# Scan stretch of a decoder layer: decay rows spread by DMA, masks made in place, group norm applied at the projection

**Trace summary.** The page is one execution under the profiler, slowest core; times in us unless marked ns, Lnnn a source line. Parts: engine busy times, 40 slices in busy tenths (PEclk is TensorE's granted clock), DMA queues, the critical chain, the costliest instruction groups (busy, mean ns, idle before and its releaser), DMA issues.

```text
span 1512.0 us, 19529 instructions
## 1 busy us (share of the span) xinstructions
PE 1423.5 (94%) x7759; PEld 849.0 (56%) x7759; DVE 552.2 (37%) x1006; ACT 373.0 (25%) x556; POOL 64.2 (4%) x116
## 2 busy tenths in 40 slices
PE   6788978889999998999999999999999999999996
PEld 6777877777788875444444444444444444444442
DVE  5577556666666433221222212212212212212212
ACT  5466455545545432000000001001001000000101
POOL 2000000001013000000000000000000000000000
PEclk9899989999999998999999999999999999999998
DMA  6322333244476476999999999999999999999994
GB/s 206 102 94 84 95 101 104 91 137 170 170 249 248 162 310 285 404 428 429 427 427 430 428 427 428 429 428 427 428 429 429 427 429 429 428 427 429 428 427 198
DMA packets 65453, 477.36 MB, mean 316 GB/s; under 512 B 5665, under 2 KB 6817, under 8 KB 40705
## 3 DMA queue, kind: packets, MB, share of 16 engines
q1 hardware_dynamic: 64560, 473.74, 76.8%
q0 software_dynamic: 848, 3.02, 0.6%
HBM read 475.68 MB, written 1.05 MB: 315 GB/s over the span
## 4 chain that ended last, share of the span: by engine, by line
PE 76%; DVE 3%; ACT 2%; issue 1%; DMA 1%; POOL 0%; DVEq 0%; ACTq 0%
PE bank L784 30%; PE bank L794 15%; PE bank L480 12%; PE bank L808 8%; PE bank L856 5%; PE bank L836 1%; PE bank L818 1%; DVE w_lo L1255 1%; PE bank L587 1%; ACT w_hi L912 1%; DMA raw<-in_w_gate 1%; PE bank L660 0%; PE bank L827 0%; PE bank L638 0%; DMA raw<-in_w_ssm_o 0%
## 5 line engine op out<-in xcount | busy, mean ns | idle before, releaser
L784 PE MATMUL bank<-ring,xe 128*64 128x512 f32 x2048 | 448.4, 596 | 0.8 <-DVE xe L1767 0.8
L784 PEld LDWEIGHTS bank<-ring,xe 128*64 128x64 f32 x2048 | 144.6, 137 | 299.5 <-issue 298.5
L794 PE MATMUL bank<-ring,ae 128*64 128x512 f32 x1024 | 225.3, 592 | 0.0
L1255 DVE TENSOR_TENSOR w_lo<-raw,w_hi 128x2048 fp32r<-128x2048 f32 (+1 forms) x66 | 152.7, 2320 | 92.0 <-ACT w_hi L912 91.9
L480 PE MATMUL bank<-xta,w_hi 128*128 128x256 f32 x912 | 180.2, 298 | 0.2 <-issue 0.2
L1761 DVE TENSOR_TENSOR h<-bank,h 128x512 f32<-128x512 f32 x128 | 82.5, 686 | 255.6 <-PE bank L856 255.6
L1749 DVE TENSOR_SCALAR gg<-bank 128x512 f32<-128x512 f32 x32 | 22.1, 692 | 378.4 <-PE bank L784 378.4
L794 PEld LDWEIGHTS bank<-ring,ae 128*64 128x64 f32 x1024 | 73.4, 137 | 146.5 <-issue 145.8
L480 PEld LDWEIGHTS bank<-xta,w_hi 128*128 128x128 f32 x912 | 152.1, 203 | 1.1 <-issue 0.6
L808 PEld LDWEIGHTS bank<-sel,u 128*128 128x128 f32 x1024 | 126.1, 200 | 23.9 <-issue 22.7
L1196 ACT ACTIVATE gs<-gg 128x512 f32<-128x512 f32 x32 | 20.2, 630 | 462.4 <-DVE gg L1749 462.4
(11 more groups left out here) (294 smaller groups left out, 1323.2 us busy)
## 6 DMA issues: line engine op xcount, KB each, us to landing
ring<-in_w_gu SPq DMA_DIRECT2D x128, 2048.0 KB, 23.5
ring<-in_w_dn SPq DMA_DIRECT2D x64, 2048.0 KB, 22.7
raw<-in_w_in SPq DMA_DIRECT2D x24, 1024.0 KB, 5.0
raw<-in_w_ssm_o SPq DMA_DIRECT2D x8, 1024.0 KB, 5.2
raw<-in_w_gate SPq DMA_DIRECT2D x8, 1024.0 KB, 5.2
raw<-in_w_ckv SPq DMA_DIRECT2D x8, 1024.0 KB, 5.9
raw<-in_w_attn_o SPq DMA_DIRECT2D x4, 1024.0 KB, 5.0
raw<-in_w_out SPq DMA_DIRECT2D x4, 1024.0 KB, 5.3
```

What stands on the lines that cost most here:

```text
L784: res = mm(bank[b][SLOTS * n:SLOTS * n + SLOTS, :], xe[:, 2 * k + kk, :], w[:, at:at + TN], start=False, stop=k == GU_TILES - 1 and kk == ...
L794: res = mm(bank[2][SLOTS * n:SLOTS * n + SLOTS, :], ae[:, 4 * q + kk, :], ring[m % RING][:, cols], start=False, stop=q == DN_TILES - 1 and ...
L1255: V.tensor_tensor(w_lo[t % HL][:, :, 0:width], raw[t % RAW][:, :, 0:width], w_hi[t % HL][:, :, 0:width].bitcast(F32), ALU.subtract).then_i ...
```

**Old kernel.**

| | before |
|---|---|
| time, median of 3 | 1516.38 us (1514.86 to 1519.62) |
| profiled execution | 1513.88 us, span 1512.0 us |
| PE busy | 1423.5 us (94%) |
| DVE busy | 552.2 us (37%) |
| ACT busy | 373.0 us (25%) |
| POOL busy | 64.2 us (4%) |
| DMA | 477.36 MB, mean 316 GB/s |

**Computes.**

```python
a_cum = jnp.cumsum(a, axis=-1)                      # over the 128 tokens of a chunk
seg = a_cum[..., :, None] - a_cum[..., None, :]
lmat = jnp.exp(jnp.where(causal, seg, -jnp.inf))
cb = jnp.einsum('bclgn,bcsgn->bgcls', cc, bc)
y_diag = jnp.einsum('bgcls,bgrcls,bcsgrp->bclgrp', cb, lmat, xdt)
y_off = jnp.einsum('bclgn,cbgrpn,bgrcl->bclgrp', cc, prev, jnp.exp(a_cum))
y = y_diag + y_off + xs * d_skip
yf = (y * jax.nn.silu(z)).reshape(bsz, seq, SSM_GROUPS, D_INNER // SSM_GROUPS)
yf = yf * lax.rsqrt(jnp.mean(yf * yf, axis=-1, keepdims=True) + RMS_EPS)
ssm = (yf.reshape(bsz, seq, D_INNER) * norm_w) @ w_ssm_o
```

**Modification.** The running sums are also made with heads on partitions (two more matmuls in `decay`), copied to `acum_t`, stored to a DRAM scratch (4 groups, 2 chunks, 8 heads, 128 tokens), and loaded back by DMA with each row repeated on all 128 partitions, into `gm[c]`: 8 heads by 128 tokens, one load for each group and chunk. Subtraction, exponential and mask are done in place in `gm[c]`, eight heads at a time, over two stages, `gaps` and `masked`. The group norm's factor is no longer applied to the features: the projection takes unnormalised features (`yparts`), and the factor, now one value per token on its partition, scales the projection's result where it is read from PSUM. GpSimd adds the squares of four feature blocks before TensorE's sum. Stages are placed by the `x` tile in place of the `z` tile.

```diff
-        z = LAST_TILE["z", g]
+        z = LAST_TILE["x", g] + 2
-        for q in range(4):
-            put(z + 1 + q, "decays", g, q)
-            put(z + 2 + q, "y", g, q)
-        put(z + 6, "norm", g)
+        for c in range(NT):
+            put(z + c, "gaps", g, c)
+            put(z + 1 + c, "masked", g, c)
+            put(z + 2 + c, "y", g, c)
+        ready = max(z + 5, LAST_TILE["so", (g - 1, 1)]) if g else z + 5
+        put(ready, "yparts", g)
+        put(ready + 2, "norm", g)
-ORDER = ["decay", "pv", "pt", "probs", "scores", "cb", "norm", "y", "xt", "state", "decays",
+ORDER = ["decay", "pv", "pt", "probs", "scores", "cb", "yparts", "norm", "masked", "xt", "y", "state", "gaps",
...
 # TensorE
+                        res = mm(bank[4][0:SH, (c + 1) * P:(c + 2) * P], a_t[:, c, :], upto[:, :], start=False, stop=True,
+                                 skip_group_check=True)
-                    for i in range(4):
-                        head = GH * g + 4 * half + i
-                        res = mm(bank[4][:, i * P:(i + 1) * P], a_t[:, c, head:head + 1].to_broadcast([P, P]),
-                                 upto[:, :], start=i == 0, stop=True, skip_group_check=True)
...
-                    for m in range(TK):
-                        res = mm(bank[5][:, 0:T], ones[:, :], ysq[:, m, :], start=m == 0, stop=m == TK - 1)
+                    for c in range(NT):
+                        res = mm(bank[5][:, c:c + 1], ysq[:, 0, c * P:(c + 1) * P], ones[:, 0:1], start=c == 0, stop=True,
+                                 skip_group_check=True)
...
 # ScalarE
+                elif what == "gaps":
+                    g, c = arg
                     if c == 1:
+                        act.wait_ge(S("rows1_loaded"), 16 * (g + 1))
                         if g:
+                            act.wait_ge(S("y_made"), 2 * g)
+                        A_(cte[:, :, :], gm[1][:, :, :], ACT.Exp).then_inc(S("ea_made"), 1)
+                    act.wait_ge(S("gaps_made"), 2 * g + c + 1)
+                    A_(gm[c][:, :, :], gm[c][:, :, :], ACT.Exp).then_inc(S("lmat_made"), 1)
...
                     elif kind == "so" and arg[0] == 0:
+                        act.wait_ge(S("yrs_made"), 1)
                         for c in range(NT):
-                            res = A_(ssm[:, c, TN * arg[1]:TN * arg[1] + TN], bank[pb + c][:, :], ACT.Copy)
+                            res = A_(ssm[:, c, TN * arg[1]:TN * arg[1] + TN], bank[pb + c][:, :], ACT.Copy,
+                                     scale=stat[:, 16 + c:17 + c])
...
 # VectorE
+                elif what == "gaps":
+                    g, c = arg
+                    dve.wait_ge(S(f"rows{c}_loaded"), 16 * (g + 1))
+                    if c == 1:
+                        dve.wait_ge(S("ea_made"), g + 1)
+                    for i in range(GH):
+                        head = GH * g + i
+                        res = V.tensor_scalar(gm[c][:, i, :], gm[c][:, i, :], acum[:, c, head:head + 1], 0.0,
+                                              ALU.subtract, ALU.min)
+                    res.then_inc(S("gaps_made"), 1)
+                elif what == "masked":
...
+                    dve.wait_ge(S("lmat_made"), 2 * g + c + 1)
                     if c == 1:
+                        ch.done(V.tensor_tensor(cte[:, :, :], ct[:, g:g + 1, P:T].to_broadcast([P, GH, P]), cte[:, :, :],
+                                                ALU.mult))
+                    V.tensor_tensor(gm[c][:, :, :], gm[c][:, :, :], cbt[:, c, g:g + 1, :].to_broadcast([P, GH, P]),
+                                    ALU.mult).then_inc(S("gm_made"), 1)
...
-                    V.reciprocal(rs[:, :], rs[:, :]).then_inc(S("bank5_free"), 1)
+                    V.reciprocal(stat[:, cols], stat[:, cols]).then_inc(S("bank5_free"), 1)
...
-                    V.tensor_tensor(yt[:, :, :], yt[:, :, :],
-                                    rs[:, :].rearrange("p (o t) -> p o t", o=1).to_broadcast([P, TK, T]), ALU.mult
-                                    ).then_inc(S("yn_made"), 1)
...
-                            res = V.tensor_tensor(ssm[:, c, cols], bank[pb + c][:, :], ssm[:, c, cols], ALU.add)
+                            res = V.scalar_tensor_tensor(ssm[:, c, cols], bank[pb + c][:, :],
+                                                         stat[:, 16 + 2 * arg[0] + c:17 + 2 * arg[0] + c],
+                                                         ssm[:, c, cols], ALU.mult, ALU.add)
...
 # GpSimd
+            pool.wait_ge(S("acum_turned"), 1)
             for g in range(SG):
+                pool.dma_start(scratch[g, :, :, :].rearrange("c i l -> i c l"), acum_t[GH * g:GH * g + GH, :, :]
+                               ).then_inc(S("rows_stored"), 16)
+            pool.wait_ge(S("rows_stored"), 16 * SG)
+            def load_rows(g, c):
+                pool.dma_start(gm[c][:, :, :], scratch[g, c, :, :].rearrange("(o i) l -> o i l", o=1)
+                               .to_broadcast([P, GH, P])).then_inc(S(f"rows{c}_loaded"), 16)
+            for c in range(NT):
+                load_rows(0, c)
+            for g in range(SG):
+                if g + 1 < SG:
+                    for c in range(NT):
+                        pool.wait_ge(S("y_made"), 2 * g + c + 1)
+                        load_rows(g + 1, c)
                 pool.wait_ge(S("y_read"), 2 * (g + 1))
                 wait_read(pool, "z", g)
                 G.tensor_tensor(yt[:, :, :], yt[:, :, :], zt[g % 2][:, :, :], ALU.mult).then_inc(S("yz_made"), 1)
+                pool.wait_ge(S("ysq_made"), g + 1)
+                ch.done(G.tensor_tensor(ysq[:, 0:2, :], ysq[:, 0:2, :], ysq[:, 2:4, :], ALU.add))
+                ch.wait()
+                G.tensor_tensor(ysq[:, 0, :], ysq[:, 0, :], ysq[:, 1, :], ALU.add).then_inc(S("ysq_added"), 1)
```

More of the change, by code:

```diff
@@ L239, in layer @@
         h0 = put("h0", [P, TN])
[L240 to L243, removed]
         yt = put("yt", [P, TK, T])
         ysq = put("ysq", [P, TK, T])
-        rs = put("rs", [P, T])
+        put, cur = overlay(114 * KB)
+        gm = [put(f"gm{c}", [P, GH, P]) for c in range(NT)]
+        cte = put("cte", [P, GH, P])
+        acum_t = put("acum_t", [SH, NT, P])
+        scratch = nc.dram_tensor("decay_rows", (SG, NT, GH, P), F32, kind="Internal").ap()
         put, cur = overlay(ssd0)
@@ L505, in stage @@
                     mm(bank[4][:, NT * SH:(NT + 1) * SH], ones[:, :], a_t[:, 0, :], start=False, stop=True,
-                       skip_group_check=True).then_inc(S("bank4_full"), 1)
+                       skip_group_check=True)
+                    for c in range(NT):
+                        res = mm(bank[4][0:SH, (c + 1) * P:(c + 2) * P], a_t[:, c, :], upto[:, :], start=False, stop=True,
+                                 skip_group_check=True)
+                    res.then_inc(S("bank4_full"), 1)
                     use.next(4)
@@ L580, in stage @@
                     moved["state", g] = [(5, use.n[5])]
[L581 to L584, removed]
-                    for i in range(4):
-                        head = GH * g + 4 * half + i
-                        res = mm(bank[4][:, i * P:(i + 1) * P], a_t[:, c, head:head + 1].to_broadcast([P, P]),
-                                 upto[:, :], start=i == 0, stop=True, skip_group_check=True)
-                    res.then_inc(S("bank4_full"), 1)
-                    use.next(4)
+                elif what in ("gaps", "masked", "yparts"):
+                    pass
                 elif what == "y":
-                    g, q = arg
-                    c, half = divmod(q, 2)
+                    g, c = arg
                     b = 6 + c
-                    pe.wait_ge(S("gm_made"), 4 * g + q + 1)
-                    if c == 1 and half == 0:
+                    pe.wait_ge(S("gm_made"), 2 * g + c + 1)
+                    if c == 1:
                         wait_moved("state", g)
-                    if q == 0:
+                    else:
                         wait_moved("xt", g)
-                    if half == 0 and g:
+                    if g:
                         pe.wait_ge(S("y_read"), 2 * g - 1 + c)
-                    elif half == 0:
+                    else:
                         use.claim(b)
-                    for i in range(4):
-                        head = 4 * half + i
+                    for head in range(GH):
                         o = bank[b][64 * (head % 2):64 * (head % 2) + 64, (head // 2) * P:(head // 2 + 1) * P]
-                        first = half == 0 and i < 2
-                        res = mm(o, xdt[:, c, head * 64:head * 64 + 64], gm[q % 2][:, i, :], start=first,
+                        res = mm(o, xdt[:, c, head * 64:head * 64 + 64], gm[c][:, head, :], start=head < 2,
                                  stop=c == 0, skip_group_check=True)
                         if c == 1:
-                            res = mm(o, h0[:, head * 64:head * 64 + 64], cte[q % 2][:, i, :], start=False,
```

(85 more changed lines are left out.)

**After the run.** Run time went down by 1.6%.

The kernel after takes 1488.4 us (median of 4 runs, 1487.36 to 1492.44) against 1515.62 us (median of 4) for the kernel before on the same chip: 27.2 us less, a ratio of 0.9835 with a 95% interval of 0.9812 to 0.9857. The profiled executions have spans of 1512.0 and 1487.3 us.

The account below looks back on a forecast made before the run. TensorE was taken to set the scan's pace, VectorE close behind. Removed matmuls 27 us plus couplings 13 us made 40; giving back about 6 and regaining 2 left about 36 us: 1480 us, range 1462 to 1500.

Parts of the forecast that it names:

- TensorE sets the pace of the scan: From 227 to 302 us TensorE is busy 32.13 of 38.00 and 32.38 of 37.00 us, VectorE about 25 in each.
- its 27 us of removed matmuls: On TensorE, 128 decay matmuls (some 22 us) go and the norm's 7.6 us shrink, less 2 to 3 us added.
- two couplings of TensorE: Scan waits for scaled x leaving bank 4 (7.8 us) and the norm's reciprocal (5.8 us) go, about 13 us.
- the norm's change takes a wait and work away: Norm matmuls (7.6 us) become single columns; TensorE's 5.8 us reciprocal wait and VectorE's 7.0 us reciprocal and normalising multiply go.
- the change gives back 6 us through late splits or masks: VectorE and TensorE need nearly equal time per head group, and broadcasts share DMA with weight tiles: about 6 us lost.
- a higher clock returns 2 us: A somewhat higher granted clock, once TensorE idles less, may return 2 us.
- savings in the scan reach the end one for one: After 600 us TensorE is busy 894.02 of 912.00 us on unchanged work, so scan savings should shorten the whole equally.
- The way to the other side: Late spread rows, issued in order by GpSimd, stall VectorE and TensorE some 10 us per group: near 1525 us; slower 0.05.

**Why the prediction was right, and where it was wrong.**

- **Direction and range: right.** A gain of 36 us was forecast, to 1480 us with 1462 to 1500 as the range. The measured gain is 27.2 us, from 1515.6 to 1488.4 us. Part of the agreement is luck, since the terms behind the sum missed in both directions.
- **The main cause.** TensorE's decay products left the loop in which TensorE, VectorE and ScalarE hand each other data within one tile. With the 64 products put back on TensorE and nobody waiting for them, the scan (from the end of dense tile 13 to the end of tile 37) grew from 193.1 to 198.3 us, and the kernel took 1489.3 us, 1 us more than without them. With the same products and their waits between TensorE and VectorE the scan took 223.1 us and the kernel 1516.5 us, no less than before the change (ratio 1.0024). So in the new kernel the work outside the loop costs 5.2 us, and work and waits inside it cost 30.0 us. The new group norm adds to it: alone on the kernel before it gave 9.7 us. How the gain divides between the work and the waits of the old decays was not measured, because the kernel that put the waits back waits for bank 4 more than the kernel before did, 27.6 against 10.4 us.
- **That TensorE sets the pace of the scan, so that its 27 us of removed matmuls count in full: right in size, unproven as a cause.** The scan shrank by 31.9 us, from 225.0 to 193.1. TensorE was busy for 198.9 us of it before and for 167.9 after. The decay products had filled 21.3 us, and the norm's fell from 7.6 to 2.1 us; most of the rest is the clock. But matmuls count in full only where others wait for them, as the 19.4 us show that cost 5.2. A busy share of 85 to 88% had been read as the pace.
- **That two couplings of TensorE go, which gives 13 us more: wrong.** This is the step that failed. TensorE was idle for 26.2 us of the scan before and for 25.2 after, 1 us less. Its wait until VectorE had emptied bank 4 did go (10.4 us from 150 to 370 us), but the state product's wait for the norm's reciprocal went from 5.8 to 7.0 us, and the `y` products waited 13.1 us for VectorE in place of 5.0. The prediction counted TensorE's side of the waits alone. VectorE's side is where the coupling was paid: it stood idle for 82.8 us of the scan before and for 58.2 after. Of the 82.8 us, 10.9 were waits for the decay products alone, and the next weight split stands behind each such wait.
- **That the norm's change takes a wait and work away: right for the norm alone, not in the whole.** Alone on the kernel before it took 1503.6 against 1513.3 us, and TensorE no longer waited for the reciprocal. In the kernel with the whole change that wait is back, with 7.0 us.
- **That the change gives back 6 us through late splits or masks: right in kind, too small.** Two of its own choices cost more. Masks put off to the next tile leave VectorE idle behind ScalarE: with the masks in the same tile the kernel took 1473.7 us, about 14 us less by the ratios to the kernel before, 10.3 us of it in the scan. The fourth group, moved two tiles earlier, brought a 7.0 us wait of the state product behind the second norm: with its old place back the kernel took 1476.8 us, about 9.5 us less. Whether the two add up wasn't tried.
- **That a higher clock returns 2 us: right for the scan, wrong for the whole.** In the scan TensorE ran 20.5 us at half speed (1.2 GHz) against 30.7 us before, which is worth about 5 us. But in the 80 us behind the last dense tile the granted clock was 0.83 against 0.91, that is 27.3 against 13.7 us at half speed, worth 6.8 us, and the lead fell from 31.1 us at the last dense tile to 24.7 us at the end. The step that savings in the scan reach the end one for one therefore held through the dense tiles and not through the start of the experts.
- **The way to the other side, rows that land late: it did not occur.** The row loads land in 4.1 us (at most 8.0), and VectorE's subtractions never waited for one. The time named for it, 1525 us, is also 5 us above its own sum: four groups of 10 us on 1480 make 1520.

What stays open is why the experts start at a lower clock in the kernel after. The six other kernels that were run have the same work there, and show 13.7 or 20.5 us at half speed in the same 80 us, some with a longer scan than the kernel after and some with a shorter one.

**What to carry to other kernels.**

An engine that is 85% busy but waits for a neighbour in every round isn't thereby the pace: put its work back once without and once with its waits (here 5.2 and 30.0 us) before its durations and its waits are added as separate gains. Where in-order engines hand data to and fro, look for an engine that can leave the loop, and count the waits on both sides; a wait that goes can leave another in its place. Deferring a step by a stage helps only if something else fills the place: look at what the engine does instead, here nothing for 2.9 us at a time.

**What the runs showed of the hardware.**

GpSimd and VectorE slow each other on SBUF operands. In the kernel after, four of VectorE's instructions for the low parts of the features (L1468), 1.92 us at the 481 ns of before, took 2.71 us while GpSimd's add ran beside them:

```profile
246.32 2.71 DVE L1468 SCALAR_TENSOR_TENSOR xts<-yt,vecs,xts 128x256 fp32r<-128x256 f32 x4 [0.52 <-ACT xts L1016]
```

```profile
247.25 1.50 POOL L1872 TENSOR_TENSOR ysq<-ysq 128x512 f32<-128x512 f32 x1 [20.12 <-ACT ysq L1020]
```

In each of the four groups one of them took 1517 to 1536 ns, about the length of the add, and with the adds gone none took more than 486 ns. In the other direction, GpSimd's product with z took 4.36 us once, when it started during a VectorE weight split, and 2.4 us otherwise. The Trainium skill, page "SBUF — State Buffer", section "SBUF: two separate sides", says that the two engines share a pair of ports which one of them holds for a whole instruction while the other is blocked, and names a VectorE instruction with two SBUF inputs against a GpSimd one that reads SBUF as such a case. Both instructions here are of that form, and the trace agrees, with 1536 against 481 ns. In time it cost little here: 1485.2 us without the adds, within the interval of the kernel after.
